# Residual halves of the weights written in place, five more landing places, and a reordered first norm in a hybrid decoder layer

**Profile.** How to read it: one execution, slowest core, us unless ns; L and a number is a source line. 1 busy time by engine, 2 the same in 40 slices (tenths; PEclk the granted TensorE clock), 3 DMA queues, 4 the chain that set the end, 5 groups by cost and what they waited for, 6 DMA issues and landing times.

```text
span 197.5 us, 2818 instructions; the slowest of 8 cores (196.4 to 197.5 us)
## 1 busy us (share of the span) xinstructions
PE 187.0 (95%) x1117; PEld 134.6 (68%) x1117; DVE 79.4 (40%) x167; ACT 61.2 (31%) x109; POOL 15.8 (8%) x25
## 2 busy tenths in 40 slices
PE   6999999999979999999999999999999999999960
PEld 6997888974458888887999855877646455564410
DVE  0568894067878773552720122711010101000134
ACT  2547423249885355253421113300000000000121
POOL 7700000000000023312300000000000000000000
PEclk9999999999999999999999999999999999999998
DMA  5999999999999699922759999999999999999801
GB/s 173 249 319 291 341 336 330 352 316 303 306 298 325 220 255 294 323 85 73 247 170 256 309 300 362 329 337 340 330 355 300 324 323 331 278 382 315 306 0 53
DMA packets 16349, 55.02 MB, mean 278 GB/s; under 512 B 2000, under 2 KB 2256, under 8 KB 16336
## 3 DMA queue, kind: packets, MB, share of 16 engines
q1 hardware_dynamic: 16336, 54.84, 86.1%
HBM read 54.57 MB, written 0.26 MB: 278 GB/s over the span
## 4 chain that ended last, share of the span: by engine, by line
PE 68%; DMA 16%; DVE 4%; ACT 4%; SPq 3%; issue 3%; DVEq 0%
PE psum L1259 20%; PE psum L1077 13%; DMA raw<-in_w_k 9%; DMA raw<-in_w_lx 6%; PE psum L1001 5%; PE psum L1003 4%; PE psum L1002 4%; PE psum L1133 3%; SPq L449 3%; PE psum L1064 3%; PE psum L1063 3%; PE psum L1062 3%; PE psum L1011 2%; PE psum L1268 2%; ACT w_hi L530 2%
## 5 line engine op out<-in xcount | busy, mean ns | idle before, releaser
L1001 PE MATMUL psum<-x_hi,w_hi 128*128 128x512 f32 x64 | 26.8, 418 | 0.4 <-DVE w_lo L390 0.4
L1002 PE MATMUL psum<-x_lo,w_hi 128*128 128x512 f32 x64 | 25.3, 395 | 0.0
L1003 PE MATMUL psum<-x_hi,w_lo 128*128 128x512 f32 x64 | 25.3, 395 | 0.0
L695 ACT ACTIVATE silu<-psum 128x256 f32<-128x256 f32 (+1 forms) x6 | 2.2, 367 | 56.0 <-PE psum L1268 56.0
L1259 PE MATMUL psum<-raw,x_t 128*64 128x256 f32 x168 | 19.5, 381 | 0.0
L530 ACT ACTIVATE w_hi<-raw 128x1024 fp32r<-128x1024 f32 (+2 forms) x16 | 15.2, 952 | 9.8 <-DMA raw<-in_w_k 5.7
L390 DVE TENSOR_TENSOR w_lo<-raw,w_hi 128x1024 fp32r<-128x1024 f32 (+1 forms) x12 | 13.6, 1138 | 11.4 <-ACT w_hi L530 11.3
L1062 PE MATMUL psum<-w_hi,x_hi 128*128 128x384 f32 (+1 forms) x48 | 16.7, 349 | 0.0
L1259 PEld LDWEIGHTS psum<-raw,x_t 128*64 128x64 f32 x168 | 12.3, 137 | 6.5 <-issue 1.6
L1064 PE MATMUL psum<-w_hi,x_lo 128*128 128x384 f32 (+1 forms) x48 | 16.3, 339 | 0.0
L1063 PE MATMUL psum<-w_lo,x_hi 128*128 128x384 f32 (+1 forms) x48 | 16.3, 339 | 0.0
(11 more groups left out here) (170 smaller groups left out, 274.2 us busy)
## 6 DMA issues: line engine op xcount, KB each, us to landing
raw<-in_w_gu SPq DMA_DIRECT2D x21, 512.0 KB, 17.0
raw<-in_w_qg SPq DMA_DIRECT2D x8, 512.0 KB, 17.1
raw<-in_w_o SPq DMA_DIRECT2D x8, 512.0 KB, 8.2
raw_late<-in_w_gu SPq DMA_DIRECT2D x7, 512.0 KB, 10.2
raw_more<-in_w_dn SPq DMA_DIRECT2D x7, 512.0 KB, 17.4
raw<-in_w_k SPq DMA_DIRECT2D x6, 512.0 KB, 17.9
raw_parts<-in_w_dn SPq DMA_DIRECT2D x6, 512.0 KB, 16.3
raw_last<-in_w_gu SPq DMA_DIRECT2D x6, 512.0 KB, 15.5
```

What stands on the lines that cost most here:

```text
L1001: nc.tensor.matmul(dst, part(w_hi, w)[:, at], x_hi[:, c, :], start=c == 0, stop=False)
L1002: nc.tensor.matmul(dst, part(w_hi, w)[:, at], x_lo[:, c, :], start=False, stop=False)
L1003: last = nc.tensor.matmul(dst, part(w_lo, w)[:, at], x_hi[:, c, :], start=False, stop=c == DC - 1)
```

**Starting point.**

| | before |
|---|---|
| time, median of 3 runs | 200.62 us (200.5 to 200.66) |
| the profiled execution | 199.26 us |
| its span, slowest core | 197.5 us (all cores 196.4 to 197.5) |
| granted TensorE clock by core | 0.988 to 0.996 |
| busy: TensorE (PE) | 187.0 us, 95% |
| busy: VectorE (DVE), ScalarE (ACT), GpSimd (POOL) | 79.4, 61.2, 15.8 us |
| DMA | 55.02 MB, mean 278 GB/s |
| last matmul ends, second norm begins | 190.85 us |
| second norm to the end of the span | 6.6 us |

**Reference program.**

```python
def reference(x, ...):
    proj = einsum('bsd,dn->bsn', x, w_in)
    fq, fk, fv, ff, mq, mk, mv, lx, lg = split(proj)
    y_fox = fox_attention(fq, fk, fv, log_sigmoid(ff + b_fgate))   # causal softmax, decay bias
    y_moba = moba_attention(mq, mk, mv)                            # causal softmax
    y_lru = gelu(lg) * rglru_branch(lx, ...)                       # conv, gates, scan
    y = headwise_rmsnorm(concatenate([y_fox, y_moba, y_lru]), out_norm_g)
    x = layer_norm(ALPHA * x + y @ w_out, ln1_g, ln1_b)            # ALPHA = 2 ** 0.25
    hid = silu(x @ w_ffn_gate) * (x @ w_ffn_up)                    # 1024 -> 2816
    return layer_norm(ALPHA * x + hid @ w_ffn_down, ln2_g, ln2_b)
```

**Change tried.**

- `w_lo` is written in place over the raw unit instead of in a buffer of its own; the 4 places of `w_lo` and one place of `w_hi` become five more places of `raw` (22). `w_hi` has 3 places. A split unit's place is loaded again only when TensorE has used the unit.
- The 5 late places open in the load order at K 2 instead of K 5, the early gate/up unit is loaded behind K 4's release instead of VF 2's, and the splits of K 2 to VF 3 stand later in the orders of ScalarE and VectorE.
- The copy of q for the transposes stands ahead of the root (Sqrt) on ScalarE.
- The residual of the first norm is added by a TensorE matmul with ALPHA times the identity into the sums. The statistics are exchanged by VectorE and ScalarE, one direction each. Both norms centre and scale by column halves, the first in quarters.
- x1 is transposed in four pieces, each copied by ScalarE, the last two between the first gate/up units. The warm-up is 24 transposes.

Lines that only replace `part(w_lo, w)` by `w_low(w)` and the list of semaphores are left out.

```diff
--- before
+++ after
@@ -99,12 +99,12 @@
-    SLOTS = 4
-    RAW = 17
+    SLOTS = 3
+    RAW = 22
     LATE_RAW = 5
...
     LAST_RAW = 7
-    HOMES = (RAW, LATE_RAW, MORE_RAW, LAST_RAW, 2 * SLOTS, 1)
+    HOMES = (RAW, LATE_RAW, MORE_RAW, LAST_RAW, SLOTS, 1)
     FIRST = [sum(HOMES[:k]) for k in range(len(HOMES) + 1)]
@@ -116,12 +116,14 @@
     common = ctx.enter_context(ExitStack())
+    low_view = ExitStack()
+    raw_low = sb(low_view, "raw_low", [P, RAW, D], F32R)
+    low_view.close()
     raw = sb(common, "raw", [P, RAW, D])
...
     w_hi = sb(parts, "w_hi", [P, SLOTS, D], F32R)
-    w_lo = sb(parts, "w_lo", [P, SLOTS, D], F32R)
     parts.close()
-    raw_parts = sb(common, "raw_parts", [P, 2 * SLOTS, D])
+    raw_parts = sb(common, "raw_parts", [P, SLOTS, D])
     mixing = ExitStack()
@@ -130,6 +132,7 @@
     headmean = sb(common, "headmean", [P, P])
+    alpha_ident = sb(common, "alpha_ident", [P, P])
     ffz = sb(common, "ffz", [P, 6, ST * NFOX])
@@ -212,7 +215,7 @@
     B_GU, B_TR, B_ROWS = 3, 5, 0
-    B_X1 = (2, 7)
+    B_X1 = (2, 1, 5, 6)
@@ -306,12 +309,12 @@
-    def x1_tiles(b):
-        return psum[:, B_X1[b], 0:2 * P].rearrange("p (j h n) -> p j h n", j=2, h=2)
-    def x1_own(b):
-        return x1_t.rearrange("p (h j) n -> p j h n", h=2)[:, 2 * b:2 * b + 2, :, :]
+    def x1_tiles(q):
+        return psum[:, B_X1[q], 0:P].rearrange("p (h n) -> p h n", h=2)
+    def x1_own(q):
+        return x1_t.rearrange("p (h j) n -> p j h n", h=2)[:, q, :, :]
@@ -331,11 +334,12 @@
-    vf_parts = [part_place[split_number["VF", i]] for i in range(DC // 2)]
+    vf_parts = {part_place[split_number["VF", i]]: i for i in range(DC // 2)}
     after_vf = []
     for i in range(DC // 2):
-        after_vf += [FIRST[2] + i, FIRST[2] + DC // 2 + i, FIRST[4] + vf_parts[i], FIRST[4] + SLOTS + vf_parts[i]]
-    OPENS = {("K", PAIRS - 1): list(range(FIRST[1], FIRST[2])),
+        after_vf += [FIRST[2] + i, FIRST[2] + DC // 2 + i]
+        after_vf += [FIRST[4] + slot for slot, last in vf_parts.items() if last == i]
+    OPENS = {("K", 2): list(range(FIRST[1], FIRST[2])),
              ("O", 0): after_vf + list(range(FIRST[3], FIRST[4]))}
@@ -357,7 +361,7 @@
         loads.append(u)
-        if before == ("VF", 2):
+        if before == ("K", 4):
             loads.append(first_gu)
@@ -374,6 +378,10 @@
+    def w_low(w):
+        u = split[w]
+        return raw_low[:, place[u[:2]], 0:u[3]]
     def part(buf, w):
@@ -387,7 +395,7 @@
         eng.wait_ge(w_hi_done, w + 1)
-        engine.tensor_tensor(part(w_lo, w), raw_of(split[w]), f32(part(w_hi, w)), ALU.subtract)\
+        engine.tensor_tensor(w_low(w), raw_of(split[w]), f32(part(w_hi, w)), ALU.subtract)\
             .then_inc(w_lo_pool if low_on_pool(split[w]) else w_lo_dve, 1)
@@ -427,7 +435,7 @@
-                    sp.wait_ge(unit_used, number["VF", vf_parts.index((slot - FIRST[4]) % SLOTS)] + 1)
+                    sp.wait_ge(unit_used, number["VF", vf_parts[slot - FIRST[4]]] + 1)
                 elif slot >= FIRST[3]:
@@ -442,8 +450,6 @@
                     sp.wait_ge(own_done, before[1] + 1)
-                elif before in split_number:
-                    sp.wait_ge(*split_low_count(before))
                 else:
@@ -469,7 +475,7 @@
             elif u[:2] == ("DN", 15):
-                sp.wait_ge(x1_done, 2)
+                sp.wait_ge(x1_done, ST)
                 load_norm(1)
@@ -497,6 +503,10 @@
         settle(nc.gpsimd.memset(f32(q_lo[:, :, :]), 0.0))
+        settle(nc.gpsimd.memset(alpha_ident[:, :], 0.0))
+        settle(nc.gpsimd.affine_select(out=alpha_ident[:, :], in_=alpha_ident[:, :], compare_op=ALU.not_equal, fill=ALPHA,
+                                       base=0, pattern=[[-1, P]], channel_multiplier=1))
@@ -598,18 +608,17 @@
         xb_copy(0)
+        xb_copy(1)
         high("K", 0)
-        xb_copy(1)
         gate(0)
...
         high("K", 1)
-        high("K", 2)
         act.wait_ge(ff_read, 1)
...
         gate(3)
-        high("K", 3)
+        high("K", 2)
         settle(nc.scalar.activation(ffz[:, 1, :], ffz[:, 0, :], ACT.Abs))
@@ -618,11 +627,11 @@
         k_high(0)
-        high("K", 4)
+        high("K", 3)
+        used("QG", DC - 1)
+        nc.scalar.activation(qg[:, :], psum[:, B_QG, :], ACT.Copy).then_inc(qg_copied, 1)
         act.wait_ge(root_arg, 1)
         nc.scalar.activation(th[:, :, :], th[:, :, :], ACT.Sqrt).then_inc(root_done, 1)
-        used("QG", DC - 1)
-        nc.scalar.activation(qg[:, :], psum[:, B_QG, :], ACT.Copy).then_inc(qg_copied, 1)
         act.wait_ge(q_turned, 1)
@@ -637,33 +646,34 @@
         pt_copy(0)
-        high("K", 5)
+        high("K", 4)
         square(0)
...
         nc.scalar.activation(decay[0:NFOX, :], psum[0:NFOX, B_DECAY, :], ACT.Copy).then_inc(decay_hi_done, 1)
-        high("VF", 0)
+        high("K", 5)
         pt_copy(1)
...
         k_high(3)
-        high("VF", 1)
+        high("VF", 0)
         pt_copy(2)
...
         k_high(4)
-        high("VF", 2)
+        high("VF", 1)
         square(3)
...
         k_high(5)
+        high("VF", 2)
+        pt_copy(4)
         high("VF", 3)
-        pt_copy(4)
         exponentials(5)
@@ -677,6 +687,8 @@
         def rstd_guess(n):
+            act.wait_ge(half_stats, n + 1)
+            nc.scalar.activation(stats_all[0:ROWS, 1, :], stats_all[ROWS:, 0, :], ACT.Copy).then_inc(halves_met, 1)
             act.wait_ge(var_done, n + 1)
@@ -684,8 +696,9 @@
         nc.scalar.preload_act_table_set("silu_and_others")
-        act.wait_ge(x1_tr, 1)
-        nc.scalar.activation(x1_own(0), x1_tiles(0), ACT.Copy).then_inc(x1_turned, 1)
+        for q in range(ST):
+            act.wait_ge(x1_tr, q + 1)
+            nc.scalar.activation(x1_own(q), x1_tiles(q), ACT.Copy).then_inc(x1_turned, 1)
@@ -833,10 +846,9 @@
         conv(0)
+        conv(1)
         low("K", 0)
-        conv(1)
         low("K", 1)
-        low("K", 2)
         dve.wait_ge(unit_used, number["VM", DC // 2 - 1] + 1)
@@ -851,7 +863,7 @@
                                      ALU.mult))
-        low("K", 3)
+        low("K", 2)
         dve.wait_ge(ff_exp, 1)
@@ -894,7 +906,7 @@
             nc.vector.tensor_tensor(y[:, t, :], xb[:, t, S - ROWS:S], gelu[:, t, :], ALU.mult).then_inc(lru_done, 1)
-        low("K", 4)
+        low("K", 3)
         mask_scores(1)
@@ -902,11 +914,12 @@
                                 ALU.subtract).then_inc(decay_lo_done, 1)
-        low("K", 5)
+        low("K", 4)
         mask_scores(2)
...
         k_low(3)
+        low("K", 5)
         norm(0)
@@ -930,41 +943,45 @@
+        def sums_of(n, cols=slice(0, BN)):
+            return z[:, cols] if n else psum[:, B_ROWS, cols]
         def stats(n):
...
             dve.wait_ge(unit_used, number[(("O", YT - 1), ("DN", F // P - 1))[n]] + 1)
-            step(nc.vector.scalar_tensor_tensor(z[:, :], x_res[:, :], ALPHA, psum[:, B_ROWS, :], ALU.mult, ALU.add))
-            settled()
-            step(nc.vector.bn_stats(stats_all[:, 0, :], z[:, :]))
-            settled()
-            for b in range(2):
-                nc.vector.tensor_copy(stats_all[rows_of(1 - b), 1, :], stats_all[rows_of(b), 0, :])\
-                    .then_inc(halves_met, 1)
+            if n == 1:
+                step(nc.vector.scalar_tensor_tensor(z[:, :], x_res[:, :], ALPHA, psum[:, B_ROWS, :], ALU.mult, ALU.add))
+                settled()
+            nc.vector.bn_stats(stats_all[:, 0, :], sums_of(n)).then_inc(half_stats, 1)
+            dve.wait_ge(half_stats, n + 1)
+            nc.vector.tensor_copy(stats_all[ROWS:, 1, :], stats_all[0:ROWS, 0, :]).then_inc(halves_met, 1)
             dve.wait_ge(halves_met, 2 * (n + 1))
...
-        def layer_norm(n, dst, done):
+        def layer_norm(n, dst, done, pieces):
             stats(n)
...
             step(nc.vector.tensor_scalar(rstd[:, 1:2], mv[:, 1:2], LN_EPS, -0.5, ALU.add, ALU.mult))
-            step(nc.vector.scalar_tensor_tensor(z[:, :], z[:, :], mv[:, 0:1], gb[:, 0, :], ALU.subtract, ALU.mult))
-            dve.wait_ge(rstd_guessed, n + 1)
-            settled()
-            step(nc.vector.tensor_scalar(rstd[:, 2:3], rstd[:, 1:2], rstd[:, 0:1], rstd[:, 0:1], ALU.mult, ALU.mult))
-            settled()
-            step(nc.vector.tensor_scalar(rstd[:, 3:4], rstd[:, 2:3], 1.5, rstd[:, 0:1], ALU.add, ALU.mult))
-            settled()
             for b in range(2):
-                cols = half_cols(b)
-                nc.vector.scalar_tensor_tensor(dst[:, cols], z[:, cols], rstd[:, 3:4], gb[:, 1, cols], ALU.mult, ALU.add)\
-                    .then_inc(done, 1)
-        dve.wait_ge(x_own_in, 16)
-        layer_norm(0, x_res, x1_done)
-        dve.wait_ge(x1_tr, 2)
-        nc.vector.tensor_copy(x1_own(1), x1_tiles(1)).then_inc(x1_turned_dve, 1)
+                step(nc.vector.scalar_tensor_tensor(z[:, half_cols(b)], sums_of(n, half_cols(b)), mv[:, 0:1],
+                                                    gb[:, 0, half_cols(b)], ALU.subtract, ALU.mult))
```

(58 more changed lines are left out.)

**Predicted.** TensorE was taken as the bound, the DMA queue nearly as tight. The q copy (1.2 us) and norm (1.0 us) would end TensorE 2.2 us sooner; late weights take back most, leaving 0.7 us: 199.9 us, range 198.2 to 201.4 us.

**After the run.** Slower: a run takes 3.3% more time than it did.

| | before | after |
|---|---|---|
| time, median | 200.64 us | 207.98 us |
| ratio to before | | 1.0332, 95% interval 1.0291 to 1.0373 |
| the profiled execution | 199.26 us | 207.89 us |
| its span, slowest core | 197.5 us | 205.4 us (all cores 200.8 to 205.4) |
| last matmul ends, second norm begins | 190.85 us | 198.52 us |

What follows compares the result with a forecast made beforehand.

Steps and rivals of the forecast that it cites:

- the weight stream is nearly as tight as TensorE, and that the new order pauses it: DMA queue: 328 GB/s from 129 to 171 us; between 99 and 113 us only about three units go out.
- The price of the pause: Loads behind the last value product: last weights land near 189.3 us, taking back most of the 2.2 us gained on TensorE.
- The strongest way to the other side: Restart costs two units (3.2 us) instead of one, TensorE waits for last down weights: 201.4 us; chance of slower 0.23.
- 1.2 us for the q copy: ScalarE's q copy follows the query product at 53.0 us instead of the root's end at 55.2 us, removing about 1.2 us.
- 1.0 us for the norm: First norm: gate/up starts about 1.7 us sooner, the residual costs TensorE 0.85 us, partly in existing waits; net 1.0 us.
- the 1.7 us of the forecast: Behind the output projection: with the first norm shortened, gate/up can start about 1.7 us sooner.

**Why the prediction was wrong.**

The main cause of the slowdown is the order of the loads. SyncE issues them in one fixed order, and a landing place may be loaded again in the changed kernel only when TensorE has used its unit. In that order four units stand behind one value product each, the last of which ends at 113.2 us, and eight places that the first three of these products have freed stand behind the fourth. From 99 to 113 us the stream of weights carried 112 GB/s instead of 244, from 113 to 129 us 255 instead of 332, and the last weights were issued at 178.9 us instead of 169.6 us; TensorE waited for weights at the end. With these places opened right behind their own product, and nothing else undone, the changed kernel took 200.8 us (1.0055 of the kernel before) instead of 208.0 us (1.0332); with the same hold-up put into the kernel before, that took 212.0 us (1.0614).

- **That the weight stream is nearly as tight as TensorE, and that the new order pauses it.** This was forecast and is right: from 129 to 171 us every core of every kernel moved 310 to 332 GB/s with its DMA engines busy for 0.98 to 1.01 of the time, also in the kernels that lag behind. The Trainium skill ("HBM Reference", "Specifications (TRN2)") says that the two cores of an HBM domain share its bandwidth, about 358 GB/s each when both stream and about 425 for one alone. The trace agrees so far as it goes: over stretches of 16 us no core moved more than 350 GB/s, before or after the change.
- **The price of the pause.** This is the step that failed. The prediction gave the restart 1.5 us, let the stream run at 0.33 MB/us from then on, and put the last weights near 189.3 us (its terms give 189.1), 1.4 us later than before. They landed at about 197.3 us (issued at 178.9 us, 18.4 us to landing), 9.4 us later. The pause and the restart were sized well: at 113 us the stream was 0.8 MB behind the kernel before (2.4 us), and from 113 to 115 us it moved 74 GB/s instead of 309 (1.4 us). The term that failed is the rate behind the restart. From 115 to 129 us the DMA engines were busy for 0.98 of the time and moved 281 GB/s instead of 335, 0.76 MB or 2.3 us; 0.5 us more were lost to 171 us and some 2.8 us behind that. The runs show that the low stretch comes with the pause: from 113 to 129 us the slowest core moved 254 GB/s where the pause was put into the kernel before, and 318 GB/s where it was taken out of the changed one. Why the stream moves less behind a pause is not settled, nor is what slows its last part.
- **The strongest way to the other side** was named rightly: the restart costs more than forecast and TensorE waits for the last down weights. But it was priced at 201.4 us, with two units of 0.5 MB lost. By 129 us the changed kernel had lost 2.0 MB, four units.
- **1.2 us for the q copy.** The copy of q was moved ahead of the root on ScalarE, and the gain was read from the slowest core alone, which waits 1.24 us for it. The other seven cores of the same execution wait 0.7 us or not at all, and the time is that of whichever core is slowest. The q copy alone gave 0.9995 of the kernel before (0.9948 to 1.0043), so 0.6% is just excluded and a smaller gain is open.
- **1.0 us for the norm.** The first gate/up unit started 1.5 us sooner behind the output projection, near the 1.7 us of the forecast, but a transpose behind each of the first two gate/up units makes them 2.55 us long instead of 1.8 us, and the residual's matmul costs 0.96 us of TensorE that is busy there. Alone, the norm part gave 1.0019 (0.9988 to 1.0050).
- **A wait that the prediction did not see.** The rounded halves `w_hi` have three places instead of four. The split of the fourth values unit then waits 3.4 us on ScalarE for the first recurrence product, the convolution comes late, and TensorE waits 0.8 us ahead of the first gate product on every core. With four such places and 21 landing places, and the loads opened in turn, the kernel took 199.7 us, 0.9987 of the kernel before, against 200.5 us (1.0037) with three on the same chip. With four places no core has that wait. That is the rest of the slowdown.

So the terms are: about 2.8% (1.0332 to 1.0055) for the loads held up, about 0.5% for the third place, and no measurable gain from the norm and the q copy. More landing places bring nothing that can be seen either: with both faults mended, and four landing places more than before, the kernel stands at 0.9987 of the kernel before (0.9960 to 1.0015).

**What to carry to other kernels.**

Where one queue loads everything in a fixed order, write down for each load what it waits for and when that happens; a place that is free early is worth nothing behind one that is freed late. A stream that already runs at its full share for the rest of the kernel never gives a pause back, so price the bytes not moved until the stream is back at its rate, not only the length of the gap and the restart. A wait that is read from the slowest core must be looked up on the others before it is put into a sum, and fewer buffers of one kind must be followed into the in-order queues of every engine that fills them.

**What the runs showed of the hardware.**

After a pause of the weight stream on all eight cores, it came back at a full share of busy DMA engines but with less moved, and not alike on all cores. From 113 to 129 us of the changed kernel, cores 3, 5 and 7 moved 310 to 313 GB/s and cores 0, 1, 2, 4 and 6 only 239 to 258; before the change all eight moved 332 to 342. This is not only the restart: from 115 to 129 us, with the DMA engines busy for 0.96 to 1.01 of the time, the three moved 311 to 322 GB/s and the others 273 to 294; before the change all eight moved 331 to 348. The three had restarted at 112.4 to 112.7 us of their own time, the others at 113.2 to 113.7 us, and the three ended their spans at 200.8 to 201.1 us, the others at 203.7 to 205.4 us. In short stretches the early core has what the late one lacks: from 115 to 117 us core 7 moved 403 GB/s and core 6 274. With the pause put into the kernel before, again one core of each of the pairs 0 and 1, 2 and 3, 4 and 5, 6 and 7 moved 313 to 322 GB/s from 113 to 129 us and the other 241 to 267. That cores which share a memory take it from each other would fit, but no run tests it, and it is not the whole: cores 0 and 1 of the changed kernel both moved little, 254 and 255 GB/s.

With the pause put into the kernel before, TensorE of the slowest core was busy 4.9 of 11 us from 180 to 191 us while it waited for weights. Its granted clock was 1.00 until 190 us, 0.84 from 190 to 192 us, 0.50 (the lower of its two levels, 1.2 GHz) from 192 to 194 us, 0.80 from 194 to 196 us, and 1.00 again from there. Sixteen gate/up matmuls took 3.37 us at first and 1.95 us 4 us later.
